# Rounding the weights of a 1-core Hymba decoder step on GpSimd instead of ScalarE

## The chip, the core and the metric

The kernel runs on one core of a Trainium2 chip. The time is the device time of one execution in microseconds; lower is better. The core has TensorE (PE; its weight loads are listed as PEld), VectorE (DVE), ScalarE (ACT), GpSimd (POOL) and SyncE (SP), which run their own instruction streams and meet only at semaphores.

## What is computed

One decoder layer over 2096 token columns (16 meta tokens, 2048 prompt tokens, 8 x 4 sample tokens) of width 1024: an input projection to 3072 columns, two token mixers side by side (an RG-LRU with a short convolution, and an HGRN2 with four heads of 128), an output projection, and a squared-ReLU MLP of width 4096.

```python
def _mixer(hn, ...):
    u = hn @ w_in
    xa, ga, qb, fb, ib, gb = split(u)
    xc = conv(xa); r, ig = sigmoid(xc @ w_ra), sigmoid(xc @ w_rx)
    log_a = -8 * r * softplus(-lam); a = exp(log_a)
    hs = scan(a, sqrt(-expm1(2 * log_a)) * ig * xc)
    y_a = hs * gelu(ga)
    ...
    o = hgrn2(silu(qb) * scale, (1 - lb) * sigmoid(-fb), ib, log(lb + (1 - lb) * sigmoid(fb)))
    y = concat(y_a, rms(o) * gn * silu(gb))
    return y @ w_out

x = x + _mixer(rmsnorm(x), ...)
x = x + square(relu(rmsnorm(x) @ w_up)) @ w_down
y = rmsnorm(x)
```

Here the reference is written shorter than it is. Everything is float32. The kernel multiplies in a reduced 32-bit format (float32r): each operand is written as a rounded part `hi` plus a remainder `lo`, and three products (hi*hi, hi*lo, lo*hi) are added up.

## The kernel before

**Two passes.** The columns are worked through in two passes: pass 0 has 1024 columns in 2 tiles of 512, pass 1 has 1072 in 3 tiles of 358, 358 and 356. Activations stand transposed, features on the partitions.

**Weight blocks.** All weights lie in memory as 96 blocks of 128 x 1024, and each pass goes over all of them: 20 for the four heads (value V, gate G, convolution input XA, forget F, query Q), 4 for the gelu branch, 8 for the output projection and 64 for the MLP in 4 groups of 8 up and 8 down. A block goes three steps: SyncE loads it into `w_st` (2 slots), ScalarE rounds it into `w_hi` (`round_weights`, a Copy from float32 to float32r), and GpSimd takes `w_lo = w_st - w_hi` (`split`, line 359). Both `w_hi` and `w_lo` have 2 slots, so block n can be rounded when TensorE is through with block n-2 (`unit_done`).

**TensorE.** A unit is one block times one column tile: 8 x 3 matmuls into one of four PSUM banks (`half_unit`, lines 386 to 388). A block is 2 units in pass 0 and 3 in pass 1. TensorE waits for `w_ready` at a block's first unit, and for the bank to be emptied (`bank_free`) before each unit. Between half units of the heads, `schedule` places pieces of the mixers by a fixed table (`SLOTS`): GATE (the two gate matmuls, line 511), VT (transposes), D (line 435), the levels L1 to L7 (line 445), KT, U, O, SS. They use four other banks, `aux`.

**DVE and ScalarE** follow the same table in program order. DVE reads the banks out (line 1072), runs the convolution (lines 1104, 1110, 1112), the gate chain (lines 1025 to 1041, whose last step is the scan), the levels (`place`, line 946, then `merge`, lines 917 to 920), and the remainders `a_lo` and `b_lo`. ScalarE does sigmoids, roots and roundings of activations; nearly all its instructions have line 572. In this program order stands also the rounding of the next block's weights: at a block's first half unit, behind all that the table put ahead of it.

**GpSimd** has nothing but the 192 splits after five memsets, SyncE nothing but the 192 loads.

## Time and profile before

| | |
|---|---|
| median of 3 runs | 2639.32 us (2638.07 to 2640.1) |
| the profiled execution's own time | 2640.1 us |
| its span | 2638.3 us |
| TensorE matmuls busy | 2508.1 us, 95% |
| TensorE weight loads busy | 2246.7 us, 85% |
| DVE busy | 1049.1 us, 40% |
| ScalarE busy | 688.5 us, 26% |
| GpSimd busy | 467.1 us, 18% |
| mean granted clock of TensorE | 0.975 |

Between the span and the execution's own time lie 1.8 us. In a row of the profile `L359` is line 359 of the kernel, `w_lo<-w_st,w_hi` is the tensor written and those read. The busy time of TensorE is modelled from its issue, so 95% is not 95% of its peak. The kernel's stages in the profiled execution: heads and gelu branch of pass 0 from 12 to 440 us, output projection to 541, MLP to 1261; the same for pass 1 from 1261 to 1745, to 1851 and to 2610; then the last norm and the stores.

### The profile page before, as it was taken

What the parts mean: (1) busy time and instruction counts of PE and PEld (TensorE: products, weight loads), DVE (VectorE), ACT (ScalarE), POOL (GpSimd) and SP (SyncE); (2) the same over time, 40 slices, a digit from 0 to 9 for tenths busy, and PEclk for the clock granted to TensorE, in tenths of its full rate; (3) what the DMA queues carried; (4) which work ended last, traced back from release to release, by engine and by line L of the source; (5) the groups of instructions that cost most, each with busy time, mean ns of one, the idle gap of its engine ahead of it and who ended that gap; (6) DMA issues with size and microseconds to landing.
All of it is one profiled execution on the core that took longest, in us unless ns stands there. A gap on an engine that the chain in (4) does not pass through costs nothing.

```text
span 2638.3 us, 33400 instructions
## 1 busy us (share of the span) xinstructions
PE 2508.1 (95%) x13358; PEld 2246.7 (85%) x13358; DVE 1049.1 (40%) x1581; ACT 688.5 (26%) x1057; POOL 467.1 (18%) x201
## 2 busy tenths in 40 slices
PE   5999998999999999999899999989999999999996
PEld 4777776878888888888898988989999999999995
DVE  6566676332121121123866566663321221211224
ACT  4232233322021121123333132233320310311321
POOL 1111111212222222222110111112121212212120
PEclk9999999999999999999999999989999999999998
DMA  3000001211111111131301101021111111111111
GB/s 126 32 32 25 33 33 55 81 40 48 48 48 48 41 46 51 44 114 48 117 28 37 41 33 33 32 100 49 40 40 48 40 47 48 40 48 41 47 48 71
DMA packets 45147, 133.29 MB, mean 51 GB/s; under 512 B 9488, under 2 KB 12688, under 8 KB 45072
## 3 DMA queue, kind: packets, MB, share of 16 engines
q1 hardware_dynamic: 27648, 100.68, 11.3%
q10 hardware_dynamic: 17424, 31.57, 3.4%
q8 instruction: 53, 0.87, 0.1%
q14 instruction: 22, 0.18, 0.0%
HBM read 121.21 MB, written 11.02 MB: 50 GB/s over the span
## 4 chain that ended last, share of the span: by engine, by line
PE 87%; DVE 10%; ACT 1%; issue 1%; ACTq 1%; DVEq 0%
PE bank L386 26%; PE bank L388 26%; PE bank L387 26%; PE aux L445 4%; DVE ea L1015 1%; DVE attn L946 1%; DVE q L917 1%; PE aux L511 1%; DVE k L918 1%; DVE xc L1112 1%; PE aux L399 1%; PE aux L435 1%; DVE a_lo L1154 1%; PE aux L469 1%; PE aux L488 1%
## 5 line engine op out<-in xcount | busy, mean ns | idle before, releaser
L386 PE MATMUL bank<-a_hi,w_hi 128*128 128x358 f32 (+2 forms) x2560 | 932.9, 364 | 47.9 <-DVE a_lo L1154 20.2
L388 PE MATMUL bank<-a_hi,w_lo 128*128 128x358 f32 (+2 forms) x2560 | 914.1, 357 | 0.0
L387 PE MATMUL bank<-a_lo,w_hi 128*128 128x358 f32 (+2 forms) x2560 | 913.6, 357 | 0.0
L359 POOL TENSOR_TENSOR w_lo<-w_st,w_hi 128x1024 fp32r<-128x1024 f32 x192 | 466.1, 2428 | 2123.8 <-ACT w_hi L572 2123.8
L386 PEld LDWEIGHTS bank<-a_hi,w_hi 128*128 128x128 f32 x2560 | 491.0, 192 | 99.5 <-issue 29.3
L387 PEld LDWEIGHTS bank<-a_lo,w_hi 128*128 128x128 f32 x2560 | 491.0, 192 | 47.4 <-issue 3.2
L388 PEld LDWEIGHTS bank<-a_hi,w_lo 128*128 128x128 f32 x2560 | 490.2, 191 | 46.4
L386 PE MATMUL bank<-b_hi,w_hi 128*128 128x512 f32 (+2 forms) x1280 | 453.6, 354 | 0.0
L387 PE MATMUL bank<-b_lo,w_hi 128*128 128x512 f32 (+2 forms) x1280 | 452.6, 354 | 0.0
L388 PE MATMUL bank<-b_hi,w_lo 128*128 128x512 f32 (+2 forms) x1280 | 452.6, 354 | 0.0
L572 ACT ACTIVATE w_hi<-w_st 128x1024 fp32r<-128x1024 f32 x192 | 201.7, 1051 | 570.6 <-PE bank L388 551.6
L1235 DVE TENSOR_TENSOR xy<-xy,bank 128x356 f32 (+3 forms) x160 | 94.6, 591 | 564.3 <-PE bank L388 564.3
L387 PEld LDWEIGHTS bank<-b_lo,w_hi 128*128 128x128 f32 x1280 | 241.1, 188 | 24.0 <-issue 0.8
L386 PEld LDWEIGHTS bank<-b_hi,w_hi 128*128 128x128 f32 x1280 | 241.0, 188 | 23.9 <-issue 0.8
L388 PEld LDWEIGHTS bank<-b_hi,w_lo 128*128 128x128 f32 x1280 | 240.9, 188 | 22.1
L1224 DVE SCALAR_TENSOR_TENSOR tmp<-bank,rs 128x356 f32<-128x356 f32 (+1 forms) x160 | 95.2, 595 | 351.4 <-PE bank L388 350.9
L572 ACT ACTIVATE a_hi<-tmp 128x356 f32 (+3 forms) x160 | 88.8, 555 | 525.8 <-DVE tmp L1224 525.8
L1227 DVE TENSOR_TENSOR a_lo<-tmp,a_hi 128x356 f32 (+3 forms) x160 | 95.3, 596 | 197.5 <-ACT tmp L572 197.5
L445 PEld LDWEIGHTS aux<-q,k 128*128 128x128 f32 x896 | 109.7, 197 | 32.8 <-DVE f L920 31.3
L445 PE MATMUL aux<-q,k 128*128 128x64 f32 x896 | 113.0, 280 | 21.3 <-DVE f L920 20.8
L946 DVE COPY_PREDICATED attn<-mask,aux 128x512 f32<-128x512 int32 (+2 forms) x72 | 51.0, 742 | 108.6 <-PE aux L445 108.6
L572 ACT ACTIVATE tmp<-tmp 128x356 f32<-128x356 f32 (+1 forms) x160 | 86.1, 538 | 0.0
(147 smaller groups left out, 1432.7 us busy)
## 6 DMA issues: line engine op xcount, KB each, us to landing
w_st<-in_wall SPq DMA_DIRECT2D x192, 512.0 KB, 3.2
xs<-in_xT ACTq DMA_DIRECT2D x8, 536.0 KB, 6.9
xy<-in_xT ACTq DMA_DIRECT2D x8, 536.0 KB, 6.8
xs<-in_xT ACTq DMA_DIRECT2D x16, 256.0 KB, 6.5
xy<-in_xT ACTq DMA_DIRECT2D x8, 512.0 KB, 7.0
out_y<-xy ACTq DMA_DIRECT2D x8, 512.0 KB, 2.7
out_y<-xy ACTq DMA_DIRECT2D x16, 179.0 KB, 2.0
s_smp<-in_state ACTq DMA_DIRECT2D x4, 512.0 KB, 4.2
```

Source lines behind the costliest of these rows:

```text
L359: pool.tensor_tensor(w_lo[:, slot, :], w_st[:, slot, :], w_hi[:, slot, :].bitcast(F32), ALU.subtract).then_inc(w_ready, 1)
L386: pe.matmul(ps, wh, xh, start=(j == 0), stop=False)
L387: pe.matmul(ps, wh, xl, start=False, stop=False)
L388: mm = pe.matmul(ps, wl, xh, start=False, stop=(j == 7))
L399: pe.matmul(open_bank(a)[:, 0:n], ones[:, :], src[:, c0:c0 + n], start=True, stop=True).then_inc(aux_done, 1)
L435: mm = pe.matmul(ps[0:rows(c), j * P:j * P + rows(c)], k[:, lo_:hi_], q[:, lo_:hi_], start=True, stop=True)
L445: mm = pe.matmul(ps[:, 64 * c:64 * c + 64], k[:, CH * c:CH * c + CH], qv[:, c, :, 1, :], start=True, stop=True)
L572: return nc.scalar.activation(out, in_, func, **kw)
L946: dve.copy_predicated(dst, mk.broadcast_to([r_, nc_, w // x, x]), src).then_inc(aux_free[u % 4], 1)
L1224: stt(z, bank[lu % 4][:, 0:w], 0.0, rs[:, c0:c0 + w], ALU.max, ALU.mult).then_inc(bank_free[lu % 4], 1)
L1227: tt(a_lo[:, 4 * qd + j, c0:c0 + w], z, a_hi[:, 4 * qd + j, c0:c0 + w].bitcast(F32), ALU.subtract).then_inc(h_ready, 1)
L1235: tt(x, x, bank[lu % 4][:, 0:w], ALU.add).then_inc(bank_free[lu % 4], 1)
```

## The change

ScalarE's two rounding functions and every call of them go. In `split` GpSimd now makes `w_hi` itself, as `w_st` times a column of ones that is read 1024 times, and raises `w_split`, then waits for its own `w_split` and subtracts as before. GpSimd takes over the wait for the load (`w_in`); the wait for `unit_done` it had already.

```diff
--- before.py
+++ after.py
@@ -355,6 +355,8 @@
 
             def split(slot, n):
 
+                pool.tensor_tensor(w_hi[:, slot, :], w_st[:, slot, :], ones[:, 0:1].broadcast_to([P, DM]),
+                                   ALU.mult).then_inc(w_split, 1)
                 pool.wait_ge(w_split, n + 1)
                 pool.tensor_tensor(w_lo[:, slot, :], w_st[:, slot, :], w_hi[:, slot, :].bitcast(F32),
                                    ALU.subtract).then_inc(w_ready, 1)
@@ -363,11 +365,14 @@
             for p in range(2):
                 for j in range(2):
                     n = BLOCKS * p + j
+                    pool.wait_ge(w_in[j], 16 * (n // 2 + 1))
                     if p:
                         pool.wait_ge(unit_done, unit_no(0, BLOCKS + j - 1, 0) if j == 0 else unit_no(1, 0, 0))
                     split(j, n)
                 with pool.Fori(1, BLOCKS // 2) as i:
                     for j in range(2):
+                        pool.wait_ge(w_in[j], 16 * i + 16 * (BLOCKS * p // 2 + 1))
+
                         pool.wait_ge(unit_done, 2 * NT[p] * i + unit_no(p, j - 1, 0))
                         split(j, 2 * i + (BLOCKS * p + j))
 
@@ -573,21 +578,6 @@
 
             act.dma_start(par[:, :], par_d).then_inc(par_in, 16)
 
-            def round_weights(p, blk):
-
-                n = BLOCKS * p + blk
-                act.wait_ge(w_in[n % 2], 16 * (n // 2 + 1))
-                if n >= 2:
-                    act.wait_ge(unit_done, unit_no(p, blk - 1, 0) if blk else unit_no(p - 1, BLOCKS - 1, 0))
-                fn(w_hi[:, n % 2, :], w_st[:, n % 2, :], ACT.Copy).then_inc(w_split, 1)
-
-            def round_weights_mlp(p, g, stage, qd, j):
-
-                n0 = BLOCKS * p + MLP0 + 8 * stage + j
-                act.wait_ge(w_in[j % 2], 128 * g + 32 * qd + 16 * (n0 // 2 + 1))
-                act.wait_ge(unit_done, 16 * NT[p] * g + 4 * NT[p] * qd + unit_no(p, MLP0 + 8 * stage + j - 1, 0))
-                fn(w_hi[:, j % 2, :], w_st[:, j % 2, :], ACT.Copy).then_inc(w_split, 1)
-
             def load_x(p, dst, b):
                 x0 = TH[0] * p
                 act.dma_start(dst[:, b, 0:TH[p]], xT[b, :, x0:x0 + TH[p]]).then_inc(x_in[b], 16)
@@ -733,8 +723,6 @@
                     fn(ge[:, c0:c0 + w], ge[:, c0:c0 + w], ACT.Gelu_apprx_tanh).then_inc(act_fn, 1)
 
 
-            for blk in range(2):
-                round_weights(0, blk)
             act.wait_ge(par_in, 16)
             act.wait_ge(prep, 3)
             fn(sp[:, 0, :], sp[:, 0, :], ACT.Exp, scale=-1.0).then_inc(prep_act, 1)
@@ -761,8 +749,6 @@
                 queue = []
                 started = False
                 for it, blk, t, half, pieces in schedule(p):
-                    if t == 0 and half == 0 and (p or blk):
-                        round_weights(p, blk + 1)
                     if ("RS", 0) in pieces:
                         piece(p, "RS", 0)
                         started = True
@@ -779,7 +765,6 @@
                     act.dma_start(csn_d, ncs[:, :, :, :]).then_inc(small_out, 16)
 
                 act.wait_ge(unit_done, unit_no(p, OUT0, 0))
-                round_weights(p, OUT0 + 1)
                 for t, (c0, w) in enumerate(TILES[p]):
                     for n, b in enumerate(OUT_ORDER):
                         if b < HEADS:
@@ -796,8 +781,6 @@
                     act.wait_ge(small_out, 16 * 2)
                     act.wait_ge(s_store, 16 * HEADS)
                 for m in range(KB):
-                    if m:
-                        round_weights(p, OUT0 + m + 1)
                     for t, (c0, w) in enumerate(TILES[p]):
                         u = unit_no(p, OUT0 + m, t)
                         bu = KB * NT[0] * p + m * NT[p] + t
@@ -817,7 +800,6 @@
 
                 def squared_relu(g, qd):
                     for j in range(4):
-                        round_weights_mlp(p, g, 0, qd, j + 1)
                         for t, (c0, w) in enumerate(TILES[p]):
                             lu = j * nt + t
 
@@ -829,9 +811,6 @@
                 with act.Fori(0, FF_GROUPS - 1) as g:
                     with act.Fori(0, 2) as qd:
                         squared_relu(g, qd)
-                    with act.Fori(0, 2) as qd:
-                        for j in range(4):
-                            round_weights_mlp(p, g, 1, qd, j + 1)
 
                 for qd in range(2):
                     squared_relu(FF_GROUPS - 1, qd)
@@ -842,8 +821,6 @@
                         load_x(1, xs, b)
                 act.wait_ge(h_ready, 8 * FF_GROUPS * sum(NT[:p + 1]))
                 for m in range(KB):
-                    if m + 1 < KB or p == 0:
-                        round_weights(p + (m + 1) // KB, (BLOCKS - KB + m + 1) % BLOCKS)
                     for t, (c0, w) in enumerate(TILES[p]):
                         evacuated(act, unit_no(p, BLOCKS - KB + m, t))
                         if m * nt + t >= 2:
```

On GpSimd the loop of pass 0 over the blocks, before. `w_st` is the loaded block, `w_split` counts rounded blocks, `unit_done` counts units of TensorE:

```order
L358 ISA [waits unit_done]
L359 TENSOR_TENSOR w_lo<-w_st,w_hi 128x1024 [waits w_split]
L358 REGISTER_ALU [waits unit_done]
L359 TENSOR_TENSOR w_lo<-w_st,w_hi 128x1024 [waits w_split]
L369 REGISTER_ALU
L369 COMPARE_AND_BRANCH
```

And of the changed kernel, the same loop:

```order
L376 ISA [waits w_in0]
L358 TENSOR_TENSOR w_hi<-w_st,ones 128x1024 [waits unit_done]
L360 ISA
L361 TENSOR_TENSOR w_lo<-w_st,w_hi 128x1024 [waits w_split]
L358 TENSOR_TENSOR w_hi<-w_st,ones 128x1024 [waits unit_done,w_in1]
L360 REGISTER_ALU
L361 TENSOR_TENSOR w_lo<-w_st,w_hi 128x1024 [waits w_split]
L372 REGISTER_ALU
L372 COMPARE_AND_BRANCH
```

Each block now has two long instructions, the first of which waits for the load and for TensorE, and not for ScalarE.

On ScalarE the place in pass 0 where head 1's forget tile is read and the gate's matmuls (in `aux`) are emptied into `ta` and `k_tok`, before:

```order
L572 ACTIVATE k<-f 128x512 [waits bank_free0]
L572 ACTIVATE f<-f 128x512
L572 ACTIVATE k<-f 128x512 [waits aux_done,bank_free1]
L572 ACTIVATE f<-f 128x512
L572 ACTIVATE w_hi<-w_st 128x1024 [waits unit_done,w_in0]
L572 ACTIVATE ta<-aux,par 128x512 [waits aux_done,rg_step]
L572 ACTIVATE k_tok<-aux,par 128x512 [waits aux_done]
L572 ACTIVATE ta<-aux,par 128x512 [waits aux_done]
```

And of the changed kernel, from the same sigmoid on:

```order
L577 ACTIVATE k<-f 128x512 [waits bank_free0]
L577 ACTIVATE f<-f 128x512
L577 ACTIVATE k<-f 128x512 [waits aux_done,bank_free1]
L577 ACTIVATE f<-f 128x512
L577 ACTIVATE ta<-aux,par 128x512 [waits aux_done,rg_step]
L577 ACTIVATE k_tok<-aux,par 128x512 [waits aux_done]
L577 ACTIVATE ta<-aux,par 128x512 [waits aux_done]
```

The rounding between the last sigmoid of the forget tile and the first of the gate is gone. The instructions of TensorE and DVE and their order are the same in both kernels.

## Rows read from the trace of the kernel before

**Rows 1.** View by windows: length, busy us by engine, PEclk, DMA share, GB/s.

```profile
549.00:1261.00 712.00, 711.95 (x3071) 576.58 (x3069) 157.78 (x217) 154.75 (x215) 155.12 (x64) 1.00 0.16 53
449.80:454.20 4.40, 4.40 (x11) 3.43 (x12) 4.40 (x8) 4.07 (x8) 0.00 (x0) 0.50 0.24 94
```

**Rows 2.** View of waits, TensorE and its loads: us in total, times, longest.

```profile
PE aux L445 <- DVE f L920: 20.8, 24, 2.4
PE aux L511 <- ACT ta L572: 14.8, 3, 5.1
...
PEld bank L386 <- POOL w_lo L359: 25.6, 2, 16.3
```

**Rows 3.** The page, instruction groups and DMA issues: weight steps and load.

```profile
L359 POOL TENSOR_TENSOR w_lo<-w_st,w_hi 128x1024 fp32r<-128x1024 f32 x192 | 466.1, 2428 | 2123.8 <-ACT w_hi L572 2123.8
L572 ACT ACTIVATE w_hi<-w_st 128x1024 fp32r<-128x1024 f32 x192 | 201.7, 1051 | 570.6 <-PE bank L388 551.6
w_st<-in_wall SPq DMA_DIRECT2D x192, 512.0 KB, 3.2
```

**Rows 4.** Timeline (start, length, engine, line) of GpSimd and DVE, convolution, pass 1.

```profile
1516.33 2.78 POOL L359 TENSOR_TENSOR w_lo<-w_st,w_hi 128x1024 fp32r<-128x1024 f32 x1 [25.44 <-ACT w_hi L572]
1516.06 0.82 DVE L1110 TENSOR_SCALAR xc<-xpad,par 128x1040 f32<-128x1040 f32 x1
1516.92 3.28 DVE L1112 SCALAR_TENSOR_TENSOR xc<-xpad,par,xc 128x1040 f32<-128x1040 f32 x1
1520.23 1.30 DVE L1112 SCALAR_TENSOR_TENSOR xc<-xpad,par,xc 128x1040 f32<-128x1040 f32 x1
```

**Rows 5.** Timeline of GpSimd and DVE, first attention head, pass 0.

```profile
101.87 2.36 POOL L359 TENSOR_TENSOR w_lo<-w_st,w_hi 128x1024 fp32r<-128x1024 f32 x1 [17.89 <-ACT w_hi L572]
102.84 0.73 DVE L930 COPY_PREDICATED attn<-mask,aux 128x512 f32<-128x512 int32 x1 [0.67 <-PE aux L435]
```

**Rows 6.** Timeline of DVE and GpSimd, start of the kernel.

```profile
15.01 1.19 DVE L1154 SCALAR_TENSOR_TENSOR a_lo<-xs,par,a_hi 128x512 fp32r<-128x512 f32 x1 [9.82 <-ACT a_hi L572]
15.61 2.81 POOL L359 TENSOR_TENSOR w_lo<-w_st,w_hi 128x1024 fp32r<-128x1024 f32 x1
```

**Rows 7.** Timeline of TensorE, DVE, ScalarE, TensorE, gate chain of head 2, pass 0.

```profile
273.01 0.39 PE L388 MATMUL bank<-a_hi,w_lo 128*128 128x512 f32 x1
272.58 1.23 DVE L1030 TENSOR_TENSOR k_tok<-k_tok,xc 128x1024 f32<-128x1024 f32 x1
273.85 1.23 DVE L1032 TENSOR_TENSOR k_tok<-k_tok,ea 128x1024 f32<-128x1024 f32 x1
275.11 2.35 DVE L1041 TENSOR_TENSOR_SCAN xy<-ta,hprev,k_tok 128x1024 f32<-128x1024 f32 x1
280.93 1.04 ACT L572 ACTIVATE w_hi<-w_st 128x1024 fp32r<-128x1024 f32 x1
281.85 0.35 PE L435 MATMUL aux<-q,k 128*128 128x128 f32 x1 [2.01 <-DVE q L1087]
```

**Rows 8.** Timeline of DVE and GpSimd, attention levels, gate block, pass 0.

```profile
311.56 0.68 DVE L1085 TENSOR_TENSOR gate<-gate,tmp 128x512 f32<-128x512 f32 x1
313.34 2.39 POOL L359 TENSOR_TENSOR w_lo<-w_st,w_hi 128x1024 fp32r<-128x1024 f32 x1 [18.51 <-ACT w_hi L572]
313.40 2.88 DVE L917 TENSOR_TENSOR q<-q,f 128x512 f32<-128x512 f32 x1
```

**Rows 9.** Timeline of ScalarE and TensorE, gate matmuls of head 1, pass 1.

```profile
1429.15 1.04 ACT L572 ACTIVATE w_hi<-w_st 128x1024 fp32r<-128x1024 f32 x1
1430.69 0.86 PE L511 MATMUL aux<-xc,w_ra 128*128 128x356 f32 x1 [5.11 <-ACT ta L572]
```

**Rows 10.** Timeline of DVE and TensorE, next bank after that gate.

```profile
1447.38 0.53 DVE L1072 TENSOR_TENSOR q<-bank,rs 128x358 f32<-128x358 f32 x1
1448.35 0.33 PE L386 MATMUL bank<-a_hi,w_hi 128*128 128x358 f32 x1
```

**Rows 11.** Timeline of TensorE, sum before the MLP, pass 0.

```profile
544.45 1.22 PE L399 MATMUL aux<-rs,ones 128*128 128x512 f32 x1 [3.44 <-DVE rs L1212]
```

## The prediction

> **What bounds the kernel now.** Read in this order. The busy table says TensorE 95%, so ask first where it is not waiting. The view by windows shows the first MLP stretch [rows 1]: 64 weight blocks in 712 us, 11.1 us each, TensorE busy 711.95, GpSimd busy 155 us with 64 instructions. There nothing but TensorE counts, unless a block's split comes late. The waits of TensorE [rows 2] name what holds it elsewhere: DVE in the attention levels (20.8) and ScalarE's ta in the gate matmuls (14.8) among the largest. The split of weights is named only twice (25.6), at the start and at one stage joint. So weight rounding is nowhere the bound in steady state. What the change touches is price per instruction [rows 3]: the split takes GpSimd 2.43 us, the rounding takes ScalarE 1.05 us, each 192 times.
>
> The third thing to see is how GpSimd and DVE disturb each other. In [rows 4] a split starts at 1516.33, while DVE's L1110 runs until 1516.88; the split takes 2.78 instead of the 2.36 of [rows 5], so it waited. DVE's next instruction, L1112, reads two tensors in SBUF, starts at 1516.92 and takes 3.28; the same instruction at 1520.23 takes 1.30. It stood until the split was through. In [rows 5] a COPY_PREDICATED whose data come from PSUM runs 0.73 us in the middle of a split, its normal time. So a DVE instruction with two SBUF tensors (or a fast one-tensor form such as L1110) and a GpSimd instruction exclude each other, one with a PSUM operand is free. [rows 6] shows the turn-taking: L1154 at 15.01 ends at 16.20, after the first split's end, and the second split, already queued at 15.61, takes 2.81 because it waits for L1154. Two GpSimd instructions in a row let one DVE instruction through between them, and a DVE chain pays both.
>
> **The change, part by part.** 192 roundings leave ScalarE: 191 x 1.05 = 201 us of work that mostly lies beside TensorE. GpSimd gets 192 multiplications and runs a pair (round, then split) per block. The trace has no such multiplication. Bounds: 1.05 (ScalarE's time for the same elements) and 2.8 (a split with its wait); I take 2.40, since the multiplication also reads two 1024-element patterns, the case of [rows 3]. The Trainium skill, GPSIMD Engine Reference, Engine selection, says one-input work on GpSimd is roughly line-rate and two-input work about 2x slower; if the repeated single column of ones counted as no input, the round would take about 0.9 us (an estimate from that page) and the sum below would shrink by about a third. The trace shows two-tensor instructions only, so it does not decide.
>
> A pair lasts 4.9 us and has a block of at least 11.1 us before TensorE needs it, so TensorE does not wait for weights in the MLP: 0. The weight loads follow the split and land 3.2 us later [rows 3], also inside the block: 0. In the MLP DVE's a_lo (two tensors) will be held up to 4.4 us, with 3 banks, 11 us, in hand: 0. If this cover were gone, 4.4 per block.
>
> What moves is when GpSimd starts. Today it starts after ScalarE's program order reaches the rounding; afterwards at once when the block before the previous one is done on TensorE, whatever DVE does.
>
> A, gate chain, pass 0. TensorE's query block ends at 273.4 (its last matmul starts at 273.01, [rows 7]). DVE is in L1030 (272.58 to 273.81), then L1032 and the scan L1041, all with two SBUF tensors; then the q read-out, for which TensorE already waits 2.01 us at 281.85. Today ScalarE rounds only at 280.93. Afterwards the round gets its turn at 273.81, L1032 is held 2.2 (2.88 less 0.68, what L917 and the equally large L1085 take in [rows 8]), the split follows, L1041 is held 2.2. This chain sets TensorE, so 4.4 each, 4 heads: 17.6. Below: one hold only, 8.8; above: 4.8 each, 19.
>
> B, gate matmuls, pass 1. TensorE stands 5.11 us at 1430.69 until ScalarE's ta empties a bank; ScalarE does a rounding (1429.15, 1.04) right ahead of it [rows 9]: gain 1.0. But ScalarE's input is DVE's f read-out, behind a DVE chain without a pause from the convolution on ([rows 4] is its start in the next head). Two pairs fall into it: 8.8, less 2.0 that one split costs there today (3.28 less 1.30), less 1.3 hidden under DVE's reciprocals and PSUM reads (an estimate, without a row). 5.5 less 1.0 = 4.5, times 4: 18. Below 1.2 each (one pair hidden), above 6.8.
>
> C, next bank, pass 1. After the gate, L1072 at 1447.38 empties the bank that TensorE takes at 1448.35, 0.44 later [rows 10]. The pair issued at the query block's end (1443.6) holds L1036 and the scan ahead of it: 4.4 less 0.44 = 4.0, times 4: 16. Below 0, if the pair starts inside the scan and the small copies behind it are not held; above 4.4.
>
> D, attention levels, both passes. Every level's DVE work is on TensorE's path. At the gate block's end today a split holds L917 until 316.28 [rows 8]. Afterwards the round starts at 311.0 and holds L1085 (311.56) until 313.3; the split runs 314.0 to 316.4 and L917 ends 0.8 later than now. At the value block's end L917 meets no split today and will be held for what is left of one, about 1.4 (1.8 in pass 1; both estimates from the order of the pieces). Four heads each: 8.1 and 9.5, together 17.6. Below 5, above 25.
>
> E, joints. The sum before each MLP waits for L1212 [rows 11]; the pair is issued at the same moment as that last unit's DVE chain and holds L1206 and L1212: 2.8 and 3.1. The others are estimates with the same 2.2 per hold. Start of pass 1: 3.3 less ScalarE's rounding 1.0 = 2.3. Before the output stage of pass 1: 0.9. Start of the kernel: splits come 4 us sooner, gain about 2, but both next pairs fall on DVE's chain of small two-tensor steps: +2.6, between -3 and +5. Together 11.7.
>
> F, clock. After the 9.5 us gap in front of 449.8 TensorE runs at 0.50 of its clock, the lower of its two levels, 1.2 GHz, for 4.4 us of work [rows 1]. Eight or nine gaps of 4 to 7 us are new; a stretch like that loses 2.2 us, and I take more than half as hidden behind waits that DVE sets: 7, between 0 and 20.
>
> Sum 17.6 + 18 + 16 + 17.6 + 11.7 + 7 = 88 us on the profiled execution's own 2640.1 us: 2728. The median of the runs shown is 2639.3; I forecast 2727.
>
> **The rivals.** *Cheap round* (the multiplication takes near 1.05 us): each pair holds 3.2 instead of 4.4, A to D fall to about 40, E and F to 15: 2695. For it, one operand is one column; against it, GpSimd's only long form here takes 2.4. This is the rule on one input named above. *Deeper clock loss*: each stretched gap costs a full low-clock stretch that is not hidden: 20 more than F, and some levels follow: 2755. *Not slower*: the pair fits where DVE is idle or reads PSUM, as splits mostly do today, and ScalarE's roundings go from TensorE's waits: 3 x 1.04 at the gate, 1.06 at the start of pass 1, 2.0 at the kernel's start, 1.06 at the output stage, 7 in all: 2632. It decides if the pair misses L1032 and L1041. For it speaks that the margin is only 0.4 us (block end at 273.4, L1030's end at 273.81); against it, that GpSimd won such a race in [rows 4]. *GpSimd becomes the bound*: needs a round above 11.1 - 2.4 = 8.7 us; each further us costs 192 us. Nothing speaks for it. The Trainium skill, SBUF — State Buffer, Who interferes with whom, calls the shared port an exclusive lock for the whole instruction; a split of bandwidth instead would stretch both sides and leave about half the sum. By the lock rule, the trace agrees (2.88 and 3.28 against 0.68 and 1.30).
>
> **How the numbers follow.** Forecast 0.62, cheap round 0.14, deeper clock loss 0.12, not slower 0.08, GpSimd as bound 0.01, the rest spread between. All but the fourth are slower by far more than 0.2%, which is about what can be told from no change here. Of the fourth, 0.05 is faster, 0.03 the same. Range: lower ends of B, C and D together give some 45 less, upper ends some 40 more; with both neighbours in, 2675 to 2766.
>
> **What would show it.** Right: GpSimd 384 long instructions, about 930 us; the multiplication at 2.4; L1032 and L1041 of pass 0 at 3.4 and 4.5 us; TensorE's wait for q before L435 at 6.4 instead of 2.0; its waits at L511 near 9.6, a new wait of 4 us for L1072's q in pass 1; MLP stretches unchanged at 11.1 us per block; the mean clock lower. Wrong: DVE's two-tensor times unchanged, the round near 1 us, or TensorE waiting for w_lo in the MLP.

## The result and the profile after

| | before | after |
|---|---|---|
| median | 2639.71 us (2638.07 to 2640.39, 4 runs) | 2696.61 us (2695.48 to 2698.7, 4 runs) |
| span of the profiled execution | 2638.3 us | 2694.2 us |

The ratio is 1.0219, 95% interval 1.0204 to 1.0233: the change costs 57 us, or 2.2%. The forecast was 2727 in a range of 2675 to 2766. The time lies in the range; the forecast loss of 88 us was half as large again as the measured one.

The busy table and the two groups of GpSimd on the page of the changed kernel (lines have moved: the rounding is line 358, the split line 361, and lines of TensorE are 5 higher, most of DVE's 23 lower, than before):

```profile
PE 2515.4 (93%) x13358; PEld 2254.2 (84%) x13358; DVE 1243.5 (46%) x1581; ACT 499.6 (19%) x865; POOL 858.4 (32%) x393
...
L358 POOL TENSOR_TENSOR w_hi<-w_st,ones 128x1024 fp32r<-128x1024 f32 x192 | 367.0, 1912 | 1773.5 <-PE bank L393 1770.5
...
L361 POOL TENSOR_TENSOR w_lo<-w_st,w_hi 128x1024 fp32r<-128x1024 f32 x192 | 490.5, 2554 | 15.0
```

In what follows the *round* is the instruction that makes `w_hi`, the *split* the subtraction behind it, the *pair* both for one block. A DVE instruction is *held* when it takes longer than the same instruction alone; the difference is the hold. A *turn* is the moment at which one of the two engines ends an instruction and the other, which waited for it, begins.

TensorE's busy time rises by 7.3 us (2508.1 to 2515.4), GpSimd's from 467.1 to 858.4. The rounding takes 1.91 us, against 1.05 on ScalarE [rows 3] and against the 2.40 that the prediction took. The split's mean rises from 2.43 to 2.55. DVE has the same 1581 instructions, but is busy 1243.5 us instead of 1049.1: 194 us of standing still that counts as busy. ScalarE falls from 688.5 to 499.6.

TensorE's waits in the view by waits (us in total, times, longest):

```profile
PE aux L516 <- ACT ta L577: 28.2, 4, 8.6
PE aux L450 <- DVE f L897: 25.7, 24, 2.6
PE aux L440 <- DVE q L1064: 22.4, 4, 5.6
PE bank L391 <- DVE a_lo L1131: 19.5, 2, 14.1
PE bank L391 <- DVE a_lo L1171: 17.9, 2, 9.0
PE bank L391 <- DVE v L1049: 13.3, 1, 13.3
PE bank L391 <- DVE q L1049: 11.1, 4, 3.5
PE aux L404 <- DVE rs L1189: 10.6, 2, 5.6
...
```

Set against the same view of before [rows 2], these waits and TensorE's own busy time are the whole loss. The wait of the gate matmuls (L516) rises from 14.8 to 28.2, of the levels (L450) from 20.8 to 25.7, of D (L440) from 8.1 to 22.4. The wait on q's bank, L391 behind L1049's q, is new: 11.1. Then come joints: the first bank of the heads 9.2 to 13.3, the sum before the MLP 6.1 to 10.6, and two that fall a little (the two a_lo rows together 38.7 to 37.4, ScalarE's rs, among the rows left out, 5.2 to 3.0). Sum of all rows of this view: 105.6 before, 154.4 now, +48.8. With the 7.3 us of TensorE's own busy time that is 56.1, and the spans differ by 55.9.

The steady state has not moved. The view by windows for the same 712 us of the first MLP stretch as in [rows 1]:

```profile
569.50:1281.50 712.00, 711.95 (x3073) 576.47 (x3071) 225.30 (x217) 91.89 (x152) 275.89 (x126) 1.00 0.15 53
```

TensorE is busy 711.95 of 712 us, as before, though DVE's busy time in it went from 157.78 to 225.30.

**The gate chain of head 2 in pass 0** (timelines of GpSimd, DVE and TensorE; start, length, engine, line), where [rows 7] showed it before:

```profile
284.22 2.08 POOL L358 TENSOR_TENSOR w_hi<-w_st,ones 128x1024 fp32r<-128x1024 f32 x1 [10.12 <-PE bank L393]
286.38 3.26 POOL L361 TENSOR_TENSOR w_lo<-w_st,w_hi 128x1024 fp32r<-128x1024 f32 x1
284.58 2.80 DVE L1009 TENSOR_TENSOR k_tok<-k_tok,ea 128x1024 f32<-128x1024 f32 x1
287.42 4.37 DVE L1018 TENSOR_TENSOR_SCAN xy<-ta,hprev,k_tok 128x1024 f32<-128x1024 f32 x1
296.18 0.55 PE L440 MATMUL aux<-q,k 128*128 128x128 f32 x1 [5.60 <-DVE q L1064]
```

The round wins its turn when DVE ends the instruction before (284.55 is the end of the former L1030). The former L1032 takes 2.80 instead of 1.23, the scan 4.37 instead of 2.35: 3.59 us, and TensorE's wait goes from 2.01 to 5.60, by 3.59. The split takes 3.26 and not 2.35, since it waited for L1009 in turn.

**The gate matmuls of head 1 in pass 1**, timelines of DVE and TensorE, to be held beside [rows 9]:

```profile
1440.40 1.24 DVE L1081 COPY xpad<-xhist 128x3 f32<-128x3 f32 x1
1441.67 2.93 DVE L1087 TENSOR_SCALAR xc<-xpad,par 128x1040 f32<-128x1040 f32 x1
1453.94 1.59 DVE L1069 TENSOR_SCALAR f<-f,lbv 128x358 f32<-128x358 f32 x1
1455.45 2.51 DVE L1070 TENSOR_SCALAR k<-k,lbv 128x358 f32<-128x358 f32 x1
1466.31 0.96 PE L516 MATMUL aux<-xc,w_ra 128*128 128x356 f32 x1 [8.60 <-ACT ta L577]
```

and some of the same DVE instructions before the change (the last row is the scan of the next paragraph):

```profile
1408.28 0.17 DVE L1104 COPY xpad<-xhist 128x3 f32<-128x3 f32 x1
1428.24 0.46 DVE L1092 TENSOR_SCALAR f<-f,lbv 128x358 f32<-128x358 f32 x1
1428.62 0.40 DVE L1093 TENSOR_SCALAR k<-k,lbv 128x358 f32<-128x358 f32 x1
1444.08 2.45 DVE L1041 TENSOR_TENSOR_SCAN xy<-ta,hprev,k_tok 128x1072 f32<-128x1072 f32 x1
```

Four instructions of DVE are held: the copy of three columns 1.24 instead of 0.17, the first tap 2.93 instead of the 0.82 of [rows 4], the forget tile's two scalings 1.59 and 2.51 instead of 0.46 and 0.40. That is 6.42 us. Before, one tap was held for 1.98 [rows 4], and ScalarE's rounding of 1.04 stood ahead of ta [rows 9]: 6.42 - 1.98 - 1.04 = 3.40, and the wait rose by 3.49.

**The bank of q behind that gate** (GpSimd, DVE, TensorE), [rows 10] of before:

```profile
1481.53 4.32 POOL L361 TENSOR_TENSOR w_lo<-w_st,w_hi 128x1024 fp32r<-128x1024 f32 x1
1479.81 3.89 DVE L1018 TENSOR_TENSOR_SCAN xy<-ta,hprev,k_tok 128x1072 f32<-128x1072 f32 x1
1483.92 1.95 DVE L1020 COPY xhist<-xpad 128x3 f32<-128x3 f32 x1
1486.91 0.43 PE L391 MATMUL bank<-a_hi,w_hi 128*128 128x358 f32 x1 [2.52 <-DVE q L1049]
```

The scan is held 1.44 (3.89 less 2.45), and then a copy of 128x3 elements 1.78, since the split has had its turn. TensorE, which found its bank ready before, waits 2.52.

**The levels at the end of a gate block in pass 0**, the place of [rows 8] (GpSimd, DVE, TensorE):

```profile
327.66 1.90 POOL L358 TENSOR_TENSOR w_hi<-w_st,ones 128x1024 fp32r<-128x1024 f32 x1 [15.88 <-PE bank L393]
328.22 1.88 DVE L1062 TENSOR_TENSOR gate<-gate,tmp 128x512 f32<-128x512 f32 x1
330.65 2.25 DVE L894 TENSOR_TENSOR q<-q,f 128x512 f32<-128x512 f32 x1
333.78 0.32 PE L450 MATMUL aux<-q,k 128*128 128x64 f32 x1 [1.62 <-DVE f L897]
```

Two DVE instructions are held, 1.20 and 1.53 us, where before one was held 2.20; the split between them began at 329.63. But GpSimd now begins 0.1 us behind the block's end, and before the split began 2.4 behind it, after ScalarE's rounding. L894 ends 5.33 us after the block's end (327.57), L917 ended 5.36 after it (310.92, [rows 8]). TensorE's wait there is 1.62 now and was 1.64.

### The profile page after: what moved, and what is told of

Same layout as the page of the kernel before. It is cut to its first block, busy times and chain, and to the rows that moved or that the text cites. A ratio compares the mean times of both kernels' runs of the same rounds, so it can differ in the third digit from the quotient of the medians.

```text
span 2694.2 us, 33253 instructions
## 1 busy us (share of the span) xinstructions
PE 2515.4 (93%) x13358; PEld 2254.2 (84%) x13358; DVE 1243.5 (46%) x1581; ACT 499.6 (19%) x865; POOL 858.4 (32%) x393
## 3 DMA queue, kind: packets, MB, share of 16 engines
q1 hardware_dynamic: 27648, 100.68, 11.1%
## 4 chain that ended last, share of the span: by engine, by line
PE 78%; DVE 17%; ACT 2%; issue 1%; ACTq 0%; DMA 0%; DVEq 0%
PE bank L391 24%; PE bank L393 23%; PE bank L392 23%; PE aux L450 4%; DVE ea L992 2%; DVE xy L1018 1%; DVE q L894 1%; DVE attn L923 1%; DVE a_lo L1131 1%; DVE xy L875 1%; PE aux L440 1%; DVE k L895 1%; DVE xc L1089 1%; PE aux L404 1%; DVE k_tok L1009 1%
## 5 line engine op out<-in xcount | busy, mean ns | idle before, releaser
L391 PE MATMUL bank<-a_hi,w_hi 128*128 128x358 f32 (+2 forms) x2560 | 935.2, 365 | 61.7 <-DVE a_lo L1131 19.5
L358 POOL TENSOR_TENSOR w_hi<-w_st,ones 128x1024 fp32r<-128x1024 f32 x192 | 367.0, 1912 | 1773.5 <-PE bank L393 1770.5
L391 PEld LDWEIGHTS bank<-a_hi,w_hi 128*128 128x128 f32 x2560 | 492.6, 192 | 113.3 <-issue 38.9
L361 POOL TENSOR_TENSOR w_lo<-w_st,w_hi 128x1024 fp32r<-128x1024 f32 x192 | 490.5, 2554 | 15.0
L391 PE MATMUL bank<-b_hi,w_hi 128*128 128x512 f32 (+2 forms) x1280 | 453.0, 354 | 0.0
L391 PEld LDWEIGHTS bank<-b_hi,w_hi 128*128 128x128 f32 x1280 | 240.9, 188 | 23.8 <-issue 0.8
L1204 DVE TENSOR_TENSOR a_lo<-tmp,a_hi 128x356 f32 (+3 forms) x160 | 151.9, 949 | 198.7 <-ACT tmp L577 198.7
L450 PEld LDWEIGHTS aux<-q,k 128*128 128x128 f32 x896 | 107.9, 194 | 37.7 <-DVE f L897 36.2
L450 PE MATMUL aux<-q,k 128*128 128x64 f32 x896 | 111.0, 277 | 26.2 <-DVE f L897 25.7
```

Of the source, the lines that this page charges most:

```text
L358: pool.tensor_tensor(w_hi[:, slot, :], w_st[:, slot, :], ones[:, 0:1].broadcast_to([P, DM]), ALU.mult).then_inc(w_split, 1)
L361: pool.tensor_tensor(w_lo[:, slot, :], w_st[:, slot, :], w_hi[:, slot, :].bitcast(F32), ALU.subtract).then_inc(w_ready, 1)
L391: pe.matmul(ps, wh, xh, start=(j == 0), stop=False)
L450: mm = pe.matmul(ps[:, 64 * c:64 * c + 64], k[:, CH * c:CH * c + CH], qv[:, c, :, 1, :], start=True, stop=True)
L1204: tt(a_lo[:, 4 * qd + j, c0:c0 + w], z, a_hi[:, 4 * qd + j, c0:c0 + w].bitcast(F32), ALU.subtract).then_inc(h_ready, 1)
```

## The experiments

All ratios are against the kernel before, run on the same chip in the same set. The kernel before took 2637 to 2649 us in these sets. In the short diffs the names are those of the kernel, and `..` stands for what is left out.

**Two full tensors.** Does the column of ones make the round cheaper than a split?

```diff
-pool.tensor_tensor(w_hi[..], w_st[..], ones[:, 0:1].broadcast_to([P, DM]), ALU.mult)
+pool.tensor_tensor(w_hi[..], w_st[..], w_st[..], ALU.mult)
```

> The round on GpSimd multiplies w_st by w_st itself (so w_hi and all results are other numbers; only the time counts): two full tensors are read instead of one tensor and one column. Theory 1 (turn-taking: a DVE instruction on two SBUF tensors waits until the GpSimd instruction that is running has ended, so each collision costs the rest of that instruction, and the cost grows with the length of the round): if the second tensor lengthens the round from 1.91 to the split's 2.4 us, the 12 gate-chain places lose 0.5 us more each and the joints a little, about 8 us in all: 2704, and the wait for q in pass 0 is 6.1 instead of 5.6. Theory 2 (the column operand has nothing to do with the 1.91, the round is short because it reads no tensor written just before): the round stays at 1.91 and the time at 2697. Theory 3 (the loss comes from when GpSimd starts, not from how long it runs): round 2.4, time 2697.

Measured: 2696.2 us, ratio 1.0199 (1.0177 to 1.0221). The group of the round in its trace:

```profile
L358 POOL TENSOR_TENSOR w_hi<-w_st 128x1024 fp32r<-128x1024 f32 x192 | 367.1, 1912 | 1770.3 <-PE bank L393 1767.1
```

1912 ns, the same to a nanosecond. A repeated column costs what a tensor costs. TensorE's waits are the same too, 155.1 us in all against 154.4, but its busy time is 2511.8 instead of 2515.4: two kernels with the same waits differ by 3.6 us there. The multiplication takes 1.91 either way, the subtraction 2.35. So the prediction's choice, the split's duration, was wrong for a reason that no row of before could show. Theory 2 has it; whether the subtraction is slower as an operation, or because it reads the tensor that GpSimd wrote just before, the runs don't tell.

**Copy as the round.**

```diff
-pool.tensor_tensor(w_hi[..], w_st[..], ones[:, 0:1].broadcast_to([P, DM]), ALU.mult)
+pool.tensor_copy(w_hi[..], w_st[..])
```

> The round on GpSimd is a copy from float32 to float32r, an instruction with one input, in the same place (GpSimd's loop over the blocks is written out, since the waits must be constants). Theory 1 (turn-taking, cost by length): if the copy takes 1.05 us the round holds DVE 0.85 less at the 12 gate-chain places and at the joints, 10 to 13 us: 2685; if it takes 1.9, nothing changes: 2697. Rival (an instruction with one input leaves DVE alone): DVE is held by splits only, about half of the loss goes: 2665, and the first gate-chain instruction on k_tok takes 1.23 us during a copy.

Measured: 2660.4 us, ratio 1.0061 (1.0039 to 1.0082). Its group and three waits of TensorE (q, levels, gate matmuls):

```profile
L358 POOL CAST w_hi<-w_st 128x1024 fp32r<-128x1024 f32 x192 | 204.8, 1067 | 1918.6 <-PE bank L395 1915.4
...
PE aux L442 <- DVE q L1066: 19.0, 4, 4.8
PE aux L452 <- DVE f L899: 16.0, 24, 1.9
PE aux L518 <- ACT ta L579: 12.8, 3, 5.1
```

The copy takes 1.07 us, 0.85 less than the multiplication, but the kernel gained 36 us, three times what theory 1 said. The rival's reason is wrong too: a copy does hold DVE (in the gate chain the former L1032 takes 1.94 us instead of 1.23). The wait for q fell as theory 1 has it, from 22.4 to 19.0, 0.85 each. The levels fell from 25.7 to 16.0, which is below the 20.8 of before the change, and q's bank from 11.1 to 5.9. The gate matmuls fell from 28.2 to 12.8. (In this kernel GpSimd's loop over the blocks is written out as well. That alone changes nothing here: the kernel with one pair in five held back, below, has the heads' loop written out with the multiplication, and waits 28.4 at the gate matmuls and 25.8 at the levels.) The rows at the forget block's end of head 1 in pass 1 tell why (GpSimd, then DVE):

```profile
1434.28 1.06 POOL L358 CAST w_hi<-w_st 128x1024 fp32r<-128x1024 f32 x1 [10.51 <-PE bank L395]
1435.41 2.36 POOL L362 TENSOR_TENSOR w_lo<-w_st,w_hi 128x1024 fp32r<-128x1024 f32 x1
1433.66 0.46 DVE L1071 TENSOR_SCALAR f<-f,lbv 128x358 f32<-128x358 f32 x1
1435.46 3.64 DVE L994 RECIPROCAL ea<-ea 128x560 f32<-128x560 f32 x1
```

DVE starts L1071 (unheld) 0.5 us before TensorE's block ends at 1434.14, which releases the pair; one later step is held 0.85, and the split falls beside a reciprocal, which isn't held. In the changed kernel DVE started the same step 0.6 us after the block's end (1453.35), two steps met the pair, and DVE lost 3.2. So the loss isn't proportional to the round's length: a race that is lost by some 1 us costs two to three.

**No round at all.** GpSimd rounds the first two blocks; afterwards w_hi keeps what it has, and w_lo is w_st less that.

```diff
-pool.tensor_tensor(w_hi[..], .., ALU.mult).then_inc(w_split, 1)
-pool.wait_ge(w_split, n + 1)
+if first:
+    pool.tensor_copy(w_hi[..], w_st[..]).then_inc(w_split, 1)
+    pool.wait_ge(w_split, slot + 1)
```

> GpSimd rounds only the first two blocks; for the other 190 w_hi keeps old contents and only the split runs (the results are other numbers), as soon as the slot is free. ScalarE doesn't round either. Theory 1 (turn-taking): at the query block's end one split holds one DVE instruction for about 2.0 us instead of two for 3.6, in pass 1 the convolution meets one instruction instead of two; A 8, B near -2 to 4 (ScalarE's roundings are gone), C 6, joints and levels 0 to 5: 2655 to 2662. Rival 1 (the early start is the whole cause, one instruction is as bad as two): 2690. Rival 2 (the round alone is the cause): 2635 or less.

Measured: 2630.7 us, ratio 0.9951 (0.9935 to 0.9966), faster than before. Two DVE rows of the gate chain of head 2, pass 0, and the gate matmuls' wait:

```profile
272.34 3.31 DVE L1009 TENSOR_TENSOR k_tok<-k_tok,ea 128x1024 f32<-128x1024 f32 x1
275.69 2.35 DVE L1018 TENSOR_TENSOR_SCAN xy<-ta,hprev,k_tok 128x1024 f32<-128x1024 f32 x1
PE aux L516 <- ACT ta L577: 10.1, 3, 3.8
```

One split holds L1009 by 2.08 (3.31 less 1.23), the scan is free. That was foreseen. I had not seen how much the removal from ScalarE and the earlier splits give back elsewhere: the gate matmuls wait 10.1 instead of 14.8, the levels 13.8 instead of 20.8, the two a_lo rows 32.9 instead of 38.7. Against these stand 8.3 more for q and 6.0 for q's bank. So the change has a gain of 9 us in it by the spans (2638.3 and 2629.4; 13 by the ratio), and the multiplications cost 65.5 (2696.2, the kernel with two full tensors, less 2630.7, of one set). That is rival 2: the loss comes with the round. Splits that start early do cost at q and its bank, and cost nothing in sum.

**GpSimd's pair in ScalarE's old place.**

```diff
 def round_weights(p, blk):   # ScalarE, waits as before the change
-    fn(w_hi[:, n % 2, :], w_st[:, n % 2, :], ACT.Copy).then_inc(w_split, 1)
+    fn(w_hi[:, n % 2, 0:1], w_st[:, n % 2, 0:1], ACT.Copy).then_inc(w_go, 1)
 def split(slot, n):
+    pool.wait_ge(w_go, n + 1)
+    pool.tensor_tensor(w_hi[..], w_st[..], ones.., ALU.mult).then_inc(w_split, 1)
```

> GpSimd still rounds and splits, but only when ScalarE has come to the place of its old program where it rounded (ScalarE copies one column there, 0.2 us, and signals). Theory 1 (turn-taking, so what counts is on which DVE instruction the pair falls): the wait for q in pass 0 goes back from 5.6 to 2.0 us (A gone, 14 us and its clock loss), the new wait on q's bank in pass 1 goes (C, 11 us), the gate matmuls of pass 1 stay at 7 to 9 (the convolution is met as before), the levels' split at the gate block's end comes 1 to 2 us later and costs 1.0 each: about 2664 in all, 2655 to 2675. Rival (place doesn't matter, 192 roundings on GpSimd cost what they cost): 2697.

Measured: 2672.6 us, ratio 1.0108 (1.0086 to 1.0130), inside the range of theory 1 and far from the rival.

```profile
PE aux L449 <- DVE f L924: 36.4, 24, 3.3
PE aux L439 <- DVE q L1091: 8.1, 4, 2.0
PE aux L515 <- ACT ta L576: 16.9, 4, 5.8
```

The wait for q is 8.1 as before the change, and the new wait on q's bank doesn't appear. But the levels wait 36.4 us (20.8 before, 25.7 in the changed kernel), 16 more where I had said 8: the pair now falls into them later, for instance 2.46 us at each gate block's end of pass 0 instead of 1.64. Here is the D term of the prediction, in the kernel that starts the pair late; the changed kernel starts it early and mostly escapes. The gate matmuls wait 16.9, not the 28 to 36 that I expected. Of the 33 us that the span is longer than before, 11.2 are TensorE's busy time (2519.3), which I had not forecast; so the total inside the range is in part luck.

**One pair in five held back.** The pair released by the query block's end waits until DVE has finished the query tensor.

```diff
+def hold_back(p, blk):
+    i, b = divmod(blk - 6, 5)
+    if blk >= 6 and b == 0 and i < HEADS:
+        return (post, post_no(p, 2, i, NT[p] - 1) + 1), None
+    return None, None
```

> The changed kernel, with one pair of each head held back: the pair that is released at the end of the query block waits until DVE has finished the query tensor (its split also until the first level's DVE work is through, in the second kernel of this set, not here). 8 of 192 pairs. Theory 1 (turn-taking on DVE's chain, place by place): A (the wait for q in pass 0, 5.6 back to 2.0, 19.6 us with its clock) and C (the wait on q's bank in pass 1, 18.2 us) go, B, the levels and the joints stay: 2697 - 38 = 2659, 2654 to 2668. Rival 1 (the pair held back falls on other critical DVE work, q times f and the first levels, 1.5 to 3.5 us each): 2670 to 2685. Rival 2 (GpSimd's total work is what costs): 2697.

Measured: 2669.8 us, ratio 1.0110 (1.0092 to 1.0127).

```profile
PE aux L451 <- DVE q L1075: 8.1, 4, 2.0
PE aux L461 <- DVE q L952: 2.6, 4, 0.8
```

Eight pairs of 192 make some 27 of the 57 us. Term A is gone to the tenth (8.1), the wait on q's bank is gone (no row), the gate matmuls wait as long as in the changed kernel. It gained 11 us less than said. A new wait of 2.6 us (q times f before the first level) is rival 1 in small; and I had counted 12 us of clock loss in the two terms, but TensorE's busy time fell only by 4.2, from 2515.4 to 2511.2.

**All critical pairs held back, first try.** Rules as in the expectation, among them, for pass 1:

```diff
+if b == 1 and p == 1:                      # pair of the next value block
+    return (post, post_no(p, 1, i, last) + 1), None
```

> The changed kernel with GpSimd's multiplication kept, and the pairs of the heads and of the stage joints held back until DVE reads PSUM or has nothing to do: start of the kernel (until the preparation steps are done), query block's end, forget block's end in pass 1, convolution in pass 1, levels (the split after the second level, the pair at the gate block's end after the last level), the first pair of the output stage, the pair at the sum before the MLP, the first pair of pass 1. Theory 1: besides A and C also B (14 us, and 2 to 3 us each that a split and ScalarE's rounding cost before the change), 1 us for each of eight gate blocks, 7 at the start and 4 to 7 at the joints: 2610 to 2625, faster than the kernel before. Rival 1 (held back pairs come too late for TensorE or fall on other DVE work): 2640 to 2665, with TensorE waiting for w_lo. Rival 2 (the loss isn't from turns): 2690.

Measured: 2662.6 us, ratio 1.0082 (1.0065 to 1.0099). Rival 1.

```profile
PE bank L422 <- POOL w_lo L363: 43.9, 10, 10.6
```

TensorE waits for weights, 10 times, up to 10.6 us. DVE's program finishes the third forget tile only after it has read the first query tile, so this pair was released at the end of the query block, when TensorE wanted its weights. The mistake was mine, in reading the order. The same kernel with the copy (and all of GpSimd's loop written out):

> The same, and the round on GpSimd is the copy of 1.05 us instead of the multiplication of 1.91. Theory 1: the pairs no longer lie on DVE's critical chain, so a shorter round gains little: 0 to 6 us less than the kernel with all pairs held back, 2608 to 2622. Rival (critical holds are left): 10 us or more less.

Measured: 2643.3 us, ratio 1.0001 (0.9991 to 1.0011), 19 us less and not 0 to 6. The late pair is on TensorE's path with its whole length, so a shorter round counts there (w_lo 43.9 to 39.0). Turns were left at the levels (12.3 to 9.6) and the state sums (3.7 to 0.4), and TensorE's busy time fell from 2511.0 to 2505.1. I had called these pairs free.

**The rule mended.**

```diff
-    return (post, post_no(p, 1, i, last) + 1), None
+    return (post, post_no(p, 1, i, last - 1) + 1), None
```

> As the kernel with all pairs held back (multiplication), but the pair at the forget block's end in pass 1 waits only until DVE has finished the second forget tile, not the third, which DVE's program finishes only after the first query tile. In the former kernel TensorE waited 9.3 to 10.6 us four times for w_lo, and the four stretches were 51.4 us longer than before the change. Theory 1 (all of the change's loss lies in turns on DVE's chain, and the late pair was the only new wait): these 51 us go: 2611, 2605 to 2620, faster than the kernel before by 1%. Rival (at its new place the pair holds the gated chain S3 or the gate matmuls' input): 2620 to 2635.

Measured: 2611.4 us, ratio 0.9889 (0.9867 to 0.9911). 2611 had been said. And with the copy:

> The same with the copy of 1.05 us as the round. From the former kernel with copies 2643, less 47 us in the same four stretches: 2596, 2590 to 2606. Rival as above: 2610 to 2625.

Measured: 2595.7 us, ratio 0.9831 (0.9810 to 0.9851), where 2596 had been said. This beats both kernels. Its busy table and waits (levels, gate matmuls):

```profile
PE 2491.3 (96%) x13358; PEld 2234.0 (86%) x13358; DVE 1181.6 (46%) x1581; ACT 499.4 (19%) x865; POOL 688.0 (27%) x393
...
PE aux L475 <- DVE f L922: 9.4, 20, 1.4
PE aux L541 <- ACT ta L602: 5.0, 3, 1.9
```

The levels wait 9.4 us instead of 20.8 before the change, the gate matmuls 5.0 instead of 14.8, weights 0.9, and TensorE's busy time is 2491.3 instead of 2508.1. DVE is still held: its busy time is 1181.6 us against 1049.1. It is held where nobody waits, in the MLP above all.

**Only the splits held back**, the kernel before with ScalarE rounding:

```diff
+for held in hold_back(p, blk):
+    if held is not None:
+        pool.wait_ge(*held)
 split(blk % 2, n)
```

> The kernel before the change (ScalarE rounds, in its old places), with only the splits held back by the same rules. It shows how much of the gain of the held kernels has to do with the change at all. Theory 1: the split alone loses 1.6 us at each gate block's end and 2 at each convolution of pass 1; held back, 2639 less 13 (levels), 8 (gate matmuls of pass 1), 2 (joints): about 2616, 2610 to 2628. Rival (splits of before are hidden, the gain of the held kernels comes from rounding early on GpSimd): 2635 to 2640.

Measured: 2604.3 us, ratio 0.9857 (0.9829 to 0.9884), 12 us better than said. Most of the 44 us between the kernel before and the best one has nothing to do with who rounds: 36 come from holding back the splits. (GpSimd's loop over the first 34 blocks is written out there too; the kernel of the next experiment has that as well, without holding anything back, and its waits in the heads are those of before: levels 21.7, gate matmuls 14.1, q 8.1.) What remains of the change is small: with the multiplication 7 us worse than this kernel (2611.4), with the copy 9 us better (2594.3 to 2596.8 against 2599.8 to 2609.1).

**MLP only.** ScalarE rounds blocks 0 to 32 of each pass, GpSimd the rest.

```diff
+if blk < MLP0 + 1:
+    split(blk % 2, ..)          # ScalarE has rounded
+else:
+    round_split(blk % 2, ..)    # multiplication and subtraction
```

> ScalarE rounds blocks 0 to 32 of each pass as before the change, GpSimd rounds blocks 33 to 95 (the MLP). Theory 1: in the MLP the pair is hidden though DVE's a_lo is held 2.2 us in most blocks; only the joints show, +2.1 and +2.3 us before the MLP and under 1 at the start of pass 1: 2643 to 2645 against 2639 to 2640 for the kernel before, a ratio of 1.001 to 1.003. Rival (the MLP shares the loss through the slower DVE or the clock, 56 us over 192 blocks spread evenly): 126 of 192 blocks, 2676.

Measured: 2650.3 us, ratio 1.0037 (1.0023 to 1.0052). TensorE's waits at the sums before the MLP and at the start of pass 1:

```profile
PE aux L415 <- DVE rs L1224: 10.6, 2, 5.6
PE aux L415 <- ACT rs L588: 6.6, 1, 6.6
```

The rival's 2676 is out. The sums before the MLP wait 10.6 instead of 6.1, as in the changed kernel. The time is 5 us above my number, though the interval of the ratio reaches down to the 1.001 to 1.003 that I had said: ScalarE's rs at the start of pass 1 waits 6.6 instead of 5.2, and TensorE's busy time is 2511.9 instead of 2508.1, which I had left out.

**Quarters.** The changed kernel, each of GpSimd's two steps cut in four.

```diff
+for c in range(4):
+    cols = slice(256 * c, 256 * c + 256)
+    ins = pool.tensor_tensor(w_hi[:, slot, cols], w_st[:, slot, cols], .., ALU.mult)
+ins.then_inc(w_split, 1)
```

> The changed kernel, released as it is, but each multiplication and each subtraction is four instructions of 128x256. The work on GpSimd is the same, apart from what an instruction costs by itself. Theory 1 (DVE waits for the end of the instruction that runs, and gets its turn between any two): a DVE instruction that meets the pair waits 0.5 to 0.65 us instead of 1.6 to 2.2, a long one such as the scan lets only one quarter pass, A falls from 3.6 to 1.2 us each, B and C likewise: 2660, 2650 to 2675, while single GpSimd instructions that wait for DVE get longer. Rival (the pair as a whole holds DVE, or GpSimd's work in total counts): 2690 to 2700.

Measured: 2648.4 us, ratio 1.0031 (1.0020 to 1.0041), 48 us less than the changed kernel with the same work on GpSimd. Gate chain of head 2 in pass 0, two DVE rows and the wait for q:

```profile
277.71 1.52 DVE L1015 TENSOR_TENSOR k_tok<-k_tok,ea 128x1024 f32<-128x1024 f32 x1
279.27 2.58 DVE L1024 TENSOR_TENSOR_SCAN xy<-ta,hprev,k_tok 128x1024 f32<-128x1024 f32 x1
PE aux L446 <- DVE q L1070: 16.2, 4, 4.0
```

The former L1032 takes 1.52 instead of 2.80, the scan 2.58 instead of 4.37. The wait for q is 16.2 in all, 4.05 each: it falls by 1.6 from the changed kernel, less than the 2.4 I had said. The pair still meets DVE's short steps behind the scan. At the levels nothing is gained in sum (25.3 against 25.7): in pass 0 the wait at the gate block's end falls from 1.62 to 0.73, and that at the value block's end rises from 1.20 to 1.60, as the four quarters of each step last longer together (0.61 and 0.74 us each, undisturbed) and meet more of DVE's short steps. What matters for the gate chain is settled: DVE waits for the instruction that runs, not for the pair, and not for a share of bandwidth, since GpSimd works longer here and the holds are 0.29 and 0.23 us instead of 1.57 and 2.02.

## Why the prediction came out as it did

Direction and mechanism held; the size was forecast 88 and is 57. Every term but the clock's came out smaller than forecast, so it isn't a matter of errors that cancel, and the wide range took them in. By its own terms, each against the waits above:

- **A, gate chain of pass 0: 17.6 forecast, 14.3 measured.** The pair won the race for L1032 and the scan in every head. The hold by the round was 1.57 instead of 2.2, since the round took 1.91 to 2.08 us and not 2.40; the hold by the split was 2.02 and near its number.
- **B, gate matmuls of pass 1: 18 forecast, 13.4 measured.** 3.5, 4.0 and 3.5 us more in the last three heads instead of 4.5, and 2.4 in the first, which hadn't waited before. The first pair held the copy and the tap, the second the forget tile's scalings: four holds as said, but of 6.4 us in all and not 8.8, and of the 1.3 us that I took as hidden nothing was.
- **C, q's bank in pass 1: 16 forecast, 11.1 measured.** The new wait is there, 3.5 us in the first head and 2.5 in the three others instead of 4. In these three the round held the scan by 1.44 only, and the split waited for the scan in turn and caught a small copy behind it.
- **D, attention levels: 17.6 forecast, 4.9 measured. This is the step that failed, 12.7 of the 31.8 us that the terms are off together.** At the gate block's end I put 0.8 us on every head and there is nothing (1.62 against 1.64): the earlier start of GpSimd gives back what the round takes. At the value block's end I put 1.4 to 1.8, and the wait rises by 0.8 in three heads of each pass and hardly in the last (-0.1 and +0.1). Part of it is again the round's price: at both places the split begins when the round has ended, so a round of 2.40 would have put 0.5 us more on each (an estimate). The old-place kernel shows that the term exists when the pair comes late: 15.6 us more than before in these waits.
- **E, joints: 11.7 forecast, 5.1 measured.** The sums before the MLP cost 4.5 (5.9 forecast). The start cost 0.8 (2.6 forecast): 4.1 more of waiting for the first bank, but TensorE began 2.2 us earlier and a second wait of 1.1 is gone. The start of pass 1 cost 0.4 (2.3 forecast): 2.6 more for a_lo, 2.2 less for ScalarE's rs. Before the output stage nothing was lost in pass 1 (0.9 forecast), and 0.7 was gained in pass 0.
- **F, clock: 7 forecast, 7.3 measured** as the growth of TensorE's busy time. The mean clock fell from 0.975 to 0.968, as forecast, but that the size fits is luck: the kernel with two full tensors has the same waits and only 3.7 us more busy time than before, and single stretches moved both ways. After the 5.6 us gap at 198.3 in head 1 the clock granted from 199 to 203 us was 0.50 (1.2 GHz); the stretch from 318 to 325 us had 0.51 before the change, and its counterpart, 332 to 340, has 1.00.

The zero for the MLP was right (711.95 of 712 us), and so was the zero for the weight loads.

The price of the multiplication was the other miss, and it lies inside the terms above: 2.40 taken from the nearest row, the split, 1.91 measured. The two kernels with other rounds bracket its worth: 36 us lie between a copy of 1.07 and the multiplication of 1.91, 42 per microsecond; by this slope 2.40 would have given some 20 us more, 2717 (an estimate). The cheap-round rival (2695) had the measured time for the wrong reason; with a round of 1.07 the kernel takes 2660, not 2695, since the rival didn't count the races that flip. The not-slower rival missed by 65 us: the pair did not fit. That its sum of gains, 7 us, is near the 9 of the kernel without a round is luck, since there q and its bank still cost 14.3 and the levels, which it doesn't name, give 7.0.

Two sums of the prediction don't come out of its own numbers. The prices of D, on four heads each, make 8.8 and 10.4 and not 8.1 and 9.5. The upper ends of B, C and D lie 18 us above their middles, not some 40; it takes the 13 of F and the ends of A and E to come to 35.

The Trainium skill, GPSIMD Engine Reference, Engine selection, calls GpSimd about twice as slow as VectorE for work with two inputs and near line rate with one. The runs agree in the main: with two inputs of 128x1024 GpSimd takes 1.91 or 2.35 us where DVE takes 1.23 [rows 7], and a copy takes it 1.07; the column of ones counts as the second input. The Trainium skill, SBUF — State Buffer, Who interferes with whom, says that the one who issues first holds the shared ports for the whole instruction: the quarters and the holds above agree.

## What to carry to other kernels

An instruction moved to GpSimd is priced by the DVE instructions that it meets, not by its length: list what DVE's waiting chains do in the microseconds after each release, and see which side wins each turn. If a release is early by slack that TensorE doesn't need, hold it back to a point where DVE reads PSUM or idles; here that was worth 36 us (2640.1 to 2604.3) with ScalarE rounding as before. When you hold work back, take the point from the waited engine's program order, and check that the weights still come in time.

## What the runs showed of the hardware that was not expected

- GpSimd takes 1.07 us for a copy of 128x1024 from float32 to float32r, 1.91 for a multiplication and 2.35 for this kernel's subtraction of the same size; a second operand that repeats one column costs the same as a tensor (1912 ns both).
- A DVE copy of 128x3 elements, 0.17 us alone, is held as long as any: 1.95 us behind a split. A DVE reciprocal isn't held: beside a pair it takes 3.30 us (128x512) and 3.64 us (128x560), alone 3.34 and 3.64.
- Between two GpSimd instructions DVE gets one turn, and GpSimd waits for it in full: a split beside the scan took 4.32 us instead of 2.35.
- TensorE's busy time doesn't follow its waits: with quarters these sum to 121.0 us, 15 more than before the change, but its busy time is 2498.7 us, 9.4 less. The mean clock is 0.975 in both, so it doesn't tell why; that stays open.
